# The last layer's orders: where ScalarE casts and VectorE takes the low parts of streamed weights

## The diff under test

Only the order of the last layer's instructions on ScalarE and VectorE changes; no operation is added or dropped, and TensorE's and the transfers' programs stay. The cast and low part of one more chunk go between the convolution taps and the tanh of keys 2 to 7. Of the first scores' neighbours, the four copies of the second group of values (`values(1)`) come in two pairs with one cast behind each, instead of four copies behind both casts. In step 1 a cast and low part come ahead of the copies of the scores for heads 0 and 1. In step 2 of heads 6 and 7 the cast up to the gate's last chunk stands ahead of the forward outputs' copies, and its low part ahead of the second direction's weights.

```
--- before.py
+++ after.py
@@ -2928,8 +2928,8 @@
     cast_to(k, act, k.ws.opens(s, "v", 0, 0) + 1)
     act.wait_ge(*k.DVE.at(s, "ones"))
 
-    def values(p):
-        for n in range(4):
+    def values(p, ns=range(4)):
+        for n in ns:
             act.wait_ge(*k.PE.at(s, "v", p, n))
             act.wait_ge(*k.PE.at(s, "num", 2 * p - 3, 1, 1))
             act_(L.VT[p % 2][:, n, :].rearrange("p (h v) -> p h v", h=2)[:, :, 0:256], halves(k.ps.of(s, "v", p, n)),
@@ -2943,6 +2943,8 @@
         if h < 2:
             act.wait_ge(*k.DVE.at(s, "em", 1))
         conv3_act(k, act, s, kind, h, dst, k.P("ocw", 16 + m), k.P("ocb", m))
+        if kind == "k" and h > 1:
+            cast_to(k, act, k.ws.chunk(s, kind, h) + 3)
         x = k.at2.take(act, s, kind, h)[:, 0:dst.shape[-1]]
         act.wait_ge(*k.DVE.at(s, kind, h))
         act_(x, dst, ACT.Tanh, scale=0.5).then_inc(*act.done(s, kind, h, "tanh"))
@@ -2952,8 +2954,10 @@
     cast_to(k, act, k.ws.chunk(s, "v", 1, 0))
     for kind, h in AHEAD:
         silu(kind, h, L.QK[h][kind == "k"])
+    values(1, (0, 1))
+    cast_to(k, act, k.ws.chunk(s, "v", 1, 0) + 1)
+    values(1, (2, 3))
     cast_to(k, act, k.ws.chunk(s, "v", 1, 0) + 2)
-    values(1)
 
     def weights_of(h, d):
         W, nm = L.WW[d], L.NMS[d]
@@ -2995,6 +2999,10 @@
                 act_(L.EMC, k.ps.of(s, "cols")[:, 64:96], ACT.Exp).then_inc(*act.done(s, "floor"))
                 k.ps.free(act, s, "cols")
         elif p == 1:
+            if h == 1:
+                cast_to(k, act, k.ws.opens(s, "o", 0, 0) + 2)
+            if h == 0:
+                cast_to(k, act, k.ws.chunk(s, "q", 1) + 2)
             for i in range(2):
                 act.wait_ge(*k.PE.at(s, "st", h, i))
                 act.wait_ge(*k.DVE.at(s, "w", h - 2, 1))
@@ -3004,6 +3012,8 @@
                 k.ps.free(act, s, "st", h, i)
             weights_of(h, 0)
         elif p == 2:
+            if h > 5:
+                cast_to(k, act, k.ws.chunk(s, "oz"[n], j, 0))
             for qb in range(2):
                 act.wait_ge(*k.DVE.at(s, "den", h, 0, qb))
                 act.wait_ge(*k.PE.at(s, "feats", j - 2, 1))
@@ -3011,8 +3021,6 @@
                      scale=den_column(k, h, 0, qb)).then_inc(*act.done(s, "forwards", h, qb))
                 k.ps.free(act, s, "num", h, 0, qb)
             weights_of(h, 1)
-            if h > 5:
-                cast_to(k, act, k.ws.chunk(s, "oz"[n], j, 0))
         elif p == 4:
             kind = "oz"[n]
             cast_to(k, act, k.ws.chunk(s, kind, j, 0) + 3)
@@ -3101,6 +3109,8 @@
         rest_to(k, dve, k.ws.chunk(s, kind, h) + 2)
         m = h + 8 * (kind == "k")
         conv3_dve(k, dve, s, kind, h, dst, k.P("ocw", m), k.P("ocw", 32 + m))
+        if kind == "k" and h > 1:
+            rest_to(k, dve, k.ws.chunk(s, kind, h) + 3)
         dve.wait_ge(*k.ACT.at(s, kind, h, "tanh"))
         v.scalar_tensor_tensor(dst, k.at2.of(s, kind, h)[:, 0:dst.shape[-1]], 1.0, dst, ALU.add,
                                ALU.mult).then_inc(*dve.done(s, "silu", h))
@@ -3167,12 +3177,16 @@
                 v.tensor_copy(L.AC, k.ps.of(s, "cols")[:, 0:64]).then_inc(*dve.done(s, "cols"))
                 k.ps.free(dve, s, "cols")
         elif p == 1:
+            if h == 1:
+                rest_to(k, dve, k.ws.opens(s, "o", 0, 0) + 2)
+            if h == 0:
+                rest_to(k, dve, k.ws.chunk(s, "q", 1) + 2)
             weights_of(h, 0)
         elif p == 2:
             sums(h, 0)
-            weights_of(h, 1)
             if h > 5:
                 rest_to(k, dve, k.ws.chunk(s, "oz"[n], j, 0))
+            weights_of(h, 1)
         elif p == 3:
             sums(h, 1)
             for qb in range(2):
```

## The computation

```
def mlstm_chunkwise(q, k, v, i_pre, f_pre, state):
...
        b = jnp.cumsum(lfc, axis=-1)
        d = jnp.where(lower, b[..., :, None] - b[..., None, :] + ic[..., None, :], -jnp.inf)
        inter = b + m[..., None]
        m_row = jnp.maximum(inter, jnp.max(d, axis=-1))
        s = jnp.einsum('bhtd,bhsd->bhts', qc, kc) * jnp.exp(d - m_row[..., None])
        w_prev = jnp.exp(inter - m_row)
        num = jnp.einsum('bhts,bhsv->bhtv', s, vc) + w_prev[..., None] * jnp.einsum('bhvd,bhtd->bhtv', C, qc)
        den = jnp.sum(s, axis=-1) + w_prev * jnp.einsum('bhd,bhtd->bht', nvec, qc)
        h = num / jnp.maximum(jnp.abs(den), jnp.exp(-m_row))[..., None]
...
def odd_mixer(h_lat, h_ctx, need_ctx, w_in, conv_w, conv_b, gate_b, head_norm, w_out):
...
        q, k, v, o, z, gates = _split(h @ w_in, ODD_SPLITS)
        qk = jax.nn.silu(dw_conv(jnp.concatenate([q, k], axis=-1), conv_w, conv_b))
...
        h = (h_f + h_b).transpose(0, 2, 1, 3).reshape(Bn, n, ML_WIDTH).astype(o.dtype) * jax.nn.sigmoid(o)
        h = rms_norm_2(h.reshape(Bn, n, ML_HEADS, ML_V), head_norm.reshape(ML_HEADS, ML_V)).reshape(Bn, n, ML_WIDTH)
        return (h * jax.nn.silu(z)) @ w_out
```

## Where the time went without the edit

| | |
|---|---|
| median of 3 runs | 1618.72 us (1618.69 to 1619.04) |
| profiled execution, own time | 1620.0 us |
| its span | 1618.2 us, 23492 instructions |
| busy in the span | PE 97%, PEld 83%, DVE 66%, ACT 52%, POOL 10% |
| PE busy in 1240 to 1270, 1270 to 1300, 1300 to 1330 us | 29.84, 28.35, 28.75 of 30 us |
| PE busy in 1390 to 1420, 1480 to 1510, 1510 to 1540, 1540 to 1570 us | 29.14, 29.14, 29.64, 29.55 of 30 us |
| PE busy in 1330 to 1360, 1360 to 1390, 1420 to 1450, 1450 to 1480 us | 30.00 of 30 us in each |
| PE busy in 1570 to 1618 us | 41.75 of 48 us |
| mean of one weight cast (L307), one low part (L324) | 1.042 us, 1.237 us |

### Profiler output for the unedited kernel

How to read it: one execution, slowest core, us unless ns; L and a number is a source line. 1 busy time by engine, 2 the same in 40 slices (tenths; PEclk the granted TensorE clock), 3 DMA queues, 4 the chain that set the end, 5 groups by cost and what they waited for, 6 DMA issues and landing times.

```text
span 1618.2 us, 23492 instructions
## 1 busy us (share of the span) xinstructions
PE 1566.3 (97%) x9140; PEld 1336.5 (83%) x9140; DVE 1069.6 (66%) x1981; ACT 834.7 (52%) x1526; POOL 155.9 (10%) x150
## 2 busy tenths in 40 slices
PE   8999999999999999999999999999999999999998
PEld 7978999879878888878888877887888878888877
DVE  7688777786777878765684656425557864545565
ACT  5876555555666555443204455533336364545564
POOL 0110111110001204100000011000003000000000
PEclk9999999999999999999999999999999999999999
DMA  7565665555365545542112111224223232323233
GB/s 261 170 239 205 232 222 196 182 209 170 116 212 178 189 143 198 167 142 92 40 39 66 53 53 39 79 78 144 97 86 117 92 123 99 116 93 112 84 120 128
DMA packets 61886, 217.70 MB, mean 135 GB/s; under 512 B 7888, under 2 KB 8144, under 8 KB 61648
## 3 DMA queue, kind: packets, MB, share of 16 engines
q1 hardware_dynamic: 60784, 214.53, 39.3%
q10 hardware_dynamic: 992, 1.67, 0.3%
HBM read 215.09 MB, written 1.05 MB: 134 GB/s over the span
## 4 chain that ended last, share of the span: by engine, by line
PE 66%; DVE 13%; ACT 10%; issue 9%; POOL 2%; DMA 0%; DVEq 0%; POOLq 0%; ACTq 0%
PE PS L357 18%; PE PS L359 18%; PE PS L358 18%; DVE WL L324 3%; ACT WH L307 3%; POOL AR L1647 2%; PE PS L2862 2%; PE PS L2172 2%; PE PS L2237 1%; PE PS L2214 1%; PE PS L515 1%; DVE X L488 1%; PE PS L1991 1%; ACT AR L1791 1%; DVE RH L539 1%
## 5 line engine op out<-in xcount | busy, mean ns | idle before, releaser
L324 DVE TENSOR_TENSOR WL<-RAWB,WH 128x1024 fp32r<-128x1024 f32 x345 | 424.9, 1237 | 224.6 <-ACT WH L307 218.7
L357 PE MATMUL PS<-RH,WH 128*128 128x256 f32 (+1 forms) x1560 | 496.8, 318 | 9.3 <-DVE RH L539 3.0
L359 PE MATMUL PS<-RH,WL 128*128 128x256 f32 (+1 forms) x1560 | 489.6, 314 | 0.0
L358 PE MATMUL PS<-RH,WH 128*128 128x256 f32 (+1 forms) x1560 | 489.6, 314 | 0.0
L307 ACT CAST WH<-RAWB 128x1024 fp32r<-128x1024 f32 x346 | 358.7, 1042 | 200.3 <-PE PS L359 193.2
L357 PEld LDWEIGHTS PS<-RH,WH 128*128 128x128 f32 x1560 | 297.3, 191 | 35.9 <-issue 6.5
L357 PE MATMUL PS<-WH,RH 128*128 128x512 f32 (+1 forms) x768 | 304.4, 396 | 9.3 <-DVE WL L324 4.4
L358 PEld LDWEIGHTS PS<-RH,WH 128*128 128x128 f32 x1560 | 297.4, 191 | 18.0 <-issue 0.2
L359 PEld LDWEIGHTS PS<-RH,WL 128*128 128x128 f32 x1560 | 297.3, 191 | 18.0
L358 PE MATMUL PS<-WL,RH 128*128 128x512 f32 (+1 forms) x768 | 296.4, 386 | 0.0
L359 PE MATMUL PS<-WH,RH 128*128 128x512 f32 (+1 forms) x768 | 296.1, 386 | 0.0
(11 more groups left out here) (374 smaller groups left out, 1660.0 us busy)
## 6 DMA issues: line engine op xcount, KB each, us to landing
RAWB<-ws SPq DMA_DIRECT2D x370, 512.0 KB, 3.5
AR<-ws SPq DMA_DIRECT2D x20, 512.0 KB, 4.7
X<-ws SPq DMA_DIRECT2D x4, 512.0 KB, 5.0
TMP<-gains SPq DMA_DIRECT2D x8, 256.0 KB, 4.3
CS<-cs SPq DMA_DIRECT2D x1, 1472.0 KB, 8.0
X<-x SPq DMA_DIRECT2D x2, 512.0 KB, 4.0
AR<-dec ACTq DMA_DIRECT2D x2, 512.0 KB, 6.3
X<-ctx SPq DMA_DIRECT2D x2, 512.0 KB, 7.7
```

The costliest lines, as they stand in the source:

```text
L324: eng.e.tensor_tensor(k.WL[:, i % SPL, :], k.RAWB[:, i % RAW, :], k.WH[:, i % SPL, :].bitcast(F32), ALU.subtract).then_inc(*eng.done("wl", i))
L357: pe.e.matmul(o, wh, xh, start=first, stop=False)
L358: pe.e.matmul(o, wh, xl, start=False, stop=False)
L359: return pe.e.matmul(o, wl, xh, start=False, stop=last)
```

## A guess before measuring

TensorE was taken to bound the last layer, so only its waits could be won: 1.5 + 3.85 = 5.35 us, less 0.85 us given back, takes 1618.72 us to 1614.2 us, range 1613.0 to 1616.4 us.

## On the chip

New time over old: 0.9958, so close to no change.

| | before | after |
|---|---|---|
| median of six runs each | 1618.95 us | 1613.22 us |
| lowest and highest | 1618.69, 1622.54 us | 1611.10, 1614.63 us |
| ratio after to before | | 0.9958, 95% interval 0.9948 to 0.9968 |
| profiled execution, its span | 1620.0 us, 1618.2 us | 1611.24 us, 1609.5 us |

The kernel is 0.42% faster. The ratio, which compares runs side by side, applied to the 1618.72 us that the prediction started from gives 0.9958 x 1618.72 = 1611.9 us (by the interval 1610.3 to 1613.5 us), 6.8 us less (5.2 to 8.4 us).

The account below looks back on a forecast made before the run.

Parts of the forecast that it names:

- the wait of the first scores for value copies: First scores start 1.65 us late behind two casts of 1.97 us; two copies ahead of the casts take 1.5 us off.
- the four waits for low parts near 1324, 1405, 1486 and 1540 us: TensorE's waits at gate chunks in the last layer, forecast to go: 1.25 + 0.9 + 0.9 + 0.8 = 3.85 us.
- the one past 1570 us: Last of TensorE's five waits for low parts, about 0.35 us, forecast to stay.
- the place between taps and tanh: Near 1404 us ScalarE idles 2.06 us before a tanh, enough for a 1.04 us cast; about 0.9 us goes, twin near 1486.
- the 5.35 us of the prediction's sum: Gain in the last layer before any give-back: 1.5 us at the first scores plus 3.85 us at four low-part waits.
- the 4.5 us forecast: Forecast gain for the whole kernel, from 1618.72 us to 1614.2 us, with 0.85 us counted as given back.
- the 0.85 us allowed for: Give-back from a low part ahead of a key's silu, casts ahead of copies, and the tail's chain of norms: 0.85 us.
- silus, the tail's norms: A 1.24 us low part ahead of a key's silu may cost; the tail's norm chain keeps part; within the 0.85 us.
- The other side: Step 2, heads 6 and 7: ScalarE blocks on TensorE's older chunk, outputs wait 3 us per head, 1621 us; slower: chance 0.03.

## Looking back

### Why the prediction had the cause right and the sum too small

The main cause of the outcome: in the last layer TensorE stood because the low part of its next weight chunk, or the copy that frees a bank, came late from ScalarE's and VectorE's queues, and the new order brings them in time. Between the same two matmuls of that layer TensorE takes 271.65 us instead of 278.31 us, 6.66 us less ("the stretch" below), and timed runs give a ratio of 0.9958 (0.9948 to 0.9968), 6.8 us less. With the cast and low part of one more chunk behind the taps of keys 2 to 7 as the only change, the stretch was 4.44 us shorter and the ratio 0.9973.

- **Right: what bounds the stage and which waits can go.** The prediction said that only TensorE's gaps can be won, named the wait of the first scores for value copies and the four waits for low parts near 1324, 1405, 1486 and 1540 us, and left the one past 1570 us. All five went and the last stayed. The waits for low parts fell from 4.1 us in five to 0.7 us in two, of which one, of 0.34 us, is new.
- **Right: the place between taps and tanh.** It said that ScalarE's idle 2.06 us before the tanh takes a cast of 1.04 us for nothing. In the kernel after, the cast of 1.04 us stands there and the idle time before the tanh is 1.12 us. With the cast moved just behind the tanh and the low part behind the key's last step, the waits near 1405 and 1486 us (1.11 and 1.10 us) and three small ones came back, and the kernel's ratio to the one before was 0.9984 (0.9974 to 0.9993) instead of 0.9958.
- **Wrong: what a wait costs was read from the idle column.** This is the step that put the time outside the range, and it has two parts, the size of the waits that show and the waits that don't. The prediction took the idle times as they stand, 3.85 us for the four low parts. From start to start they were worth 1.49 + 1.11 + 1.10 + 1.05 = 4.75 us, 0.9 us more. In this trace a matmul of 512 columns starts 0.23 us behind its forerunner but is drawn 0.39 us long, so 0.16 us of such a delay is covered, and the second matmul after a wait is 0.08 us late as well. The Trainium skill's page "Perfetto Trace Analysis", section "Identifying the Most-Contended Engine", says that "matmul busy %" is not a good measure of how close a kernel is to roofline, as pipelined TensorE instructions look smaller in the trace. This trace agrees that the busy share misleads, with 30.00 us shown busy in 30 us of 1420 to 1450 us while 0.20 us were lost at 1435 us; but here a matmul is drawn longer (0.39 us) than the time to the next one's start (0.23 us).
- **Wrong: waits that show no idle time were put at nothing.** Three chunks, behind keys 3, 5 and 7, began 0.35 us after the matmul before instead of 0.23 us, and the next one 0.31 us after that; no idle time stands beside them. They gave 0.20 us each, 0.6 us in all. With them and the scores' 1.66 us (1.5 us forecast) the waits that went were worth 7.0 us against the 5.35 us of the prediction's sum. Of the 2.2 us by which the stretch's 6.66 us exceed the 4.5 us forecast, 1.5 us are the 0.9 us of the bullet above and these 0.6 us.
- **Too large: what comes back.** Of the 0.85 us allowed for, 0.58 us was measured. It did not come where the prediction looked (silus, the tail's norms) but at the fourth chunk of the first gate, whose cast still stands behind head 1's weights: TensorE now gets there 1.7 us earlier. With the first scores left as they were, that chunk had no wait.
- **Missed: the split of the copies needs the step 1 cast.** The prediction took 1.5 us for two copies ahead of the casts, looked no further than the next projection, and listed casts ahead of copies among what may cost. That the 1.5 us came true was luck in so far as it needed a cast that the prediction gave no such part. With the split alone TensorE's wait only moved, from 1.66 us at the first scores to 2.1 us at key 2's chunk: ratio 1.0001 (0.9991 to 1.0011), stretch 0.70 us longer. Taking only the step 1 casts out of the change brought the same 2.1 us back in the trace; the ratio of that kernel, 0.9966 (0.9955 to 0.9978), overlaps with that of the full change. So 1.5 us of the total (2.08 less the 0.58 us that then vanishes) hangs on one cast for head 0. The one for head 1 names a chunk that key 2 has cast already and does nothing in the full change.
- **The other side.** It was that ScalarE, blocked by TensorE's use of an older chunk at heads 6 and 7, would delay the outputs by 3 us a head. With the earlier cast and low part of heads 6 and 7 as the only change, in one profiled execution, ScalarE was idle 2.71 us ahead of head 6's cast, but TensorE had no idle time from 1536 to 1566 us, and the stretch was 1.14 us shorter.

Open: 0.2 us of the 6.66 us is not put down to single places. The keys' part, heads 6 and 7 and the split of the copies, each alone, add to 4.44 + 1.14 - 0.70 = 4.88 us; the missing 1.8 us is the step 1 cast acting with the split: 2.08 us of wait at key 2 less the 0.58 us that returns, and 0.33 us by which the split alone had made the third chunk's wait longer.

### What to carry to other kernels

Where an engine is busy nearly all the time, as TensorE here (97%), size its waits from start to start of matched instructions and not from the idle column, and look for starts that are late without any idle time: here the waits that went were worth 7.0 us, and the prediction had read 5.35 us from the idle column. In a stream that several in-order engines prepare, follow each removed wait to the next chunk and the one behind it; a wait taken away at one place is worth only what the next chunks' preparation allows, and here one cast issued 3 us earlier decided whether 1.66 us was a gain or nothing. A cheap place for a preparing operation is a helper engine's own wait for another engine, as between taps and tanh; with the same operations just behind that wait the gain was 4.0 us smaller, 2.8 us of it at the waits that they were to remove and 1.1 us at a chunk that ScalarE then reached later.

### What the runs showed of the hardware

At the clock's upper level (granted 1.00) matmuls of 512 columns behind 128x128 weights start 0.227 us apart in this stream. The Trainium skill's page "TensorE: Matmul & The Clock Gate", section "Back-to-back issue gap", gives about 216 ns for an isolated one and about 131 ns for a sustained stream of weight loads and matmuls of 512 columns; these traces are near the first and far from the second.

The granted clock fell for a few microseconds now and then. PE and the granted clock in the kernel before (window and its length, PE busy, PEclk, DMA share, GB/s):

```profile
466.00:476.00 10.00, 7.54 (x66) 1.00 0.58 198
976.00:986.00 10.00, 8.17 (x35) 0.83 0.00 0
```

and in the kernel after:

```profile
466.00:476.00 10.00, 8.21 (x54) 0.83 0.47 146
698.00:708.00 10.00, 7.53 (x32) 0.83 0.48 167
```

The places differ between executions of the same instructions but come again: in the profiles of the eight kernels measured the clock fell fifteen times while TensorE had matmuls left, five times near 469 us, three near 702 us, four near 980 us, and once each near 98, 128 and 1308 us. Each time TensorE had been idle for 1.0 to 2.2 us just before, and each such place also passed without a fall in other executions. At the end of the kernel before, from 1614 us on, the clock was at its lower level too (0.96 on average over 1570 to 1618 us), but TensorE's last matmul had ended at 1612 us. The profile of the full change without its casts in step 1 shows the price: 1.60 us, just behind a wait in which TensorE had no matmul for 1.85 us; with the split of the copies as the only change the same wait stood there without such a fall. What lowers the clock was not tried, but the times go with it. Of the kernel before, on one chip, executions with a mean granted clock of 0.998 took 1618.6 to 1621.0 us, and those with 0.994 took 1622.3 to 1624.5 us. So a profile's span alone can't size a change of 0.4%, and how much of the 6.8 us of the timed runs comes from a clock that fell less often is not shown.
